# Earlier state products and another order of VectorE's work in a gated delta rule layer

**Profile.** One profiled execution on the slowest core, in us unless ns is written; L12 is line 12 of the kernel. 1 busy time (PEld: TensorE's weight loads), 2 busy tenths in 40 slices (PEclk: granted clock), 3 DMA queues, 4 the chain that ended last, 5 costly groups with the idle time before them and its releaser, 6 DMA issues.

```text
span 2850.7 us, 68597 instructions
## 1 busy us (share of the span) xinstructions
PE 2824.9 (99%) x25385; PEld 2750.1 (96%) x25385; DVE 1790.7 (63%) x2901; ACT 1437.1 (50%) x2205; POOL 132.5 (5%) x268
## 2 busy tenths in 40 slices
PE   8999999999999999999999999999999999999999
PEld 7999999999999999999999999999999999999999
DVE  7788888888875555555555444676655555554444
ACT  6666666766664444444444433665444444443443
POOL 1111111111110000000000000000000000000000
PEclk9999999999999999999999999999999999999999
DMA  7666666565665555555555555743555555555554
GB/s 227 189 186 192 196 188 202 165 201 175 188 192 180 193 184 179 181 180 180 181 178 183 178 183 180 218 150 128 179 178 180 181 178 183 177 181 180 182 181 149
DMA packets 521120, 519.15 MB, mean 182 GB/s; under 512 B 32127, under 2 KB 444200, under 8 KB 520664
## 3 DMA queue, kind: packets, MB, share of 16 engines
q1 hardware_dynamic: 519150, 510.29, 57.0%
q0 software_dynamic: 1152, 5.58, 0.6%
q10 hardware_dynamic: 594, 0.25, 0.0%
HBM read 492.06 MB, written 32.82 MB: 184 GB/s over the span
## 4 chain that ended last, share of the span: by engine, by line
PE 69%; ACT 0%; DVE 0%; issue 0%; DVEq 0%; ACTq 0%
PE bank L513 12%; PE bank L518 11%; PE bank L514 11%; PE upper L518 11%; PE upper L513 11%; PE upper L514 11%; PE upper L1042 0%; PE upper L1067 0%; PE upper L1053 0%; PE upper L1104 0%; DVE s_dec L2480 0%; PE upper L1043 0%; PE upper L1070 0%; ACT scores L827 0%; PE upper L1057 0%
## 5 line engine op out<-in xcount | busy, mean ns | idle before, releaser
L492 DVE TENSOR_TENSOR w_lo<-w_raw,w_hi 128x1024 fp32r<-128x1024 f32 x858 | 1050.7, 1225 | 916.7 <-ACT w_hi L485 907.9
L485 ACT ACTIVATE w_hi<-w_raw 128x1024 fp32r<-128x1024 f32 x858 | 908.6, 1059 | 1222.0 <-PE bank L518 684.0
L513 PE MATMUL bank<-h_hi,w_hi 128*128 128x264 f32 x3168 | 823.6, 294 | 2.3 <-ACT w_hi L485 1.3
L514 PE MATMUL bank<-h_lo,w_hi 128*128 128x264 f32 x3168 | 792.5, 284 | 0.0
L513 PEld LDWEIGHTS bank<-h_hi,w_hi 128*128 128x128 f32 x3168 | 596.4, 188 | 24.6 <-issue 8.8
L514 PEld LDWEIGHTS bank<-h_lo,w_hi 128*128 128x128 f32 x3168 | 597.3, 189 | 0.5
L518 PE MATMUL bank<-h_hi,w_lo 128*128 128x264 f32 x3168 | 450.3, 284 | 0.0
L518 PEld LDWEIGHTS bank<-h_hi,w_lo 128*128 128x128 f32 x3168 | 412.9, 188 | 0.0
L513 PE MATMUL upper<-h_hi,w_hi 128*128 128x264 f32 x1456 | 361.7, 285 | 0.0
L514 PE MATMUL upper<-h_lo,w_hi 128*128 128x264 f32 x1456 | 361.4, 284 | 0.0
L513 PEld LDWEIGHTS upper<-h_hi,w_hi 128*128 128x128 f32 x1456 | 274.2, 188 | 0.0
(11 more groups left out here) (446 smaller groups left out, 3622.7 us busy)
## 6 DMA issues: line engine op xcount, KB each, us to landing
w_raw<-in_w_gate_up_dram SPq DMA_DIRECT2D x704, 256.0 KB, 2.9
w_raw<-in_w_in_a_dram SPq DMA_DIRECT2D x388, 256.0 KB, 3.2
w_raw<-in_w_down_dram SPq DMA_DIRECT2D x352, 256.0 KB, 2.9
w_raw<-in_w_out_a_dram SPq DMA_DIRECT2D x128, 256.0 KB, 3.1
s_dec<-in_state_delta_dram SPq DMA_DIRECT2D x32, 512.0 KB, 6.1
out_dram<-s_dec SPq DMA_DIRECT2D x32, 512.0 KB, 5.2
w_raw<-in_w_q_b_dram SPq DMA_DIRECT2D x64, 256.0 KB, 3.1
w_raw<-in_w_o_b_dram SPq DMA_DIRECT2D x64, 256.0 KB, 2.9
```

What stands on the lines that cost most here:

```text
L485: nc.scalar.activation(w_hi[:, s % SPL, :], w_raw[:, s, :], ACT.Copy).then_inc(hi_ready, 1)
L492: ops.tensor_tensor(w_lo[:, s % SPL, :], w_raw[:, s, :], w_hi[:, s % SPL, :].bitcast(F32), ALU.subtract).then_inc(lo_ready, 1)
L513: nc.tensor.matmul(bank[bk][:, 0:T], high(t), xh, start=first, stop=False)
L514: nc.tensor.matmul(bank[bk][:, 0:T], high(t), xl, start=False, stop=False)
```

**Starting point.**

| what | value |
|---|---|
| median of three runs | 2856.97 us |
| profiled execution | 2852.48 us, span 2850.7 us |
| TensorE matmuls (PE) | busy 2824.9 us, 99% |
| VectorE (DVE) | busy 1790.7 us, 63% |
| ScalarE (ACT) | busy 1437.1 us, 50% |
| granted TensorE clock | 0.999 |

**Computes.**

```python
def gated_delta_recurrent(q, k, v, g, beta, S0):
    def token_step(S, xs):
        q_t, k_t, v_t, g_t, b_t = xs
        S = S * jnp.exp(g_t)[..., None, None]
        kv_mem = jnp.einsum('bhde,bhd->bhe', S, k_t)
        S = S + jnp.einsum('bhd,bhe->bhde', k_t, (v_t - kv_mem) * b_t[..., None])
        return S, jnp.einsum('bhde,bhd->bhe', S, q_t)
    ...
# prompt: the same rule in chunks, with the inverse of a triangular matrix per head and chunk
    t_mat = lax.linalg.triangular_solve(a_mat + eye, ...)
```

**Change tried.** In all turns but the last the state products run in step 13, behind the inverse's 64 level, into the idle bank; ScalarE copies them to SBUF (into PbT, which is not in use then), and TensorE waits for that copy before the bank's next unit. In VectorE's program the low half that stood behind step 16 stands behind step 17, the value convolution's steps stand in steps 18 (four) and 19 (two) instead of 16 to 19, and the decode query-key product and its copy move from steps 3 and 4 to step 5.

```diff
+            def state_products_out(G, src):
+                act.wait_ge(kq_pe, G + 1)
+                nc.scalar.activation(kq_rows[:, :, :], src[:, 0:2 * P], ACT.Copy).then_inc(dec_act, 1)
...
+                        if G is not None and g is not None and n == 14:
+                            state_products_out(G, idle_bank(1 - odd))
...
+            def state_products(G, out):
+                pe.wait_ge(s_loaded, 32 * G + 32)
+                pe.wait_ge(dec_padded, 5 * G + 5)
+                for r in range(2):
+                    for c in range(4):
+                        b, at = 4 * r + c, P * r + 32 * c
+                        m = nc.tensor.matmul(out[32 * c:32 * c + 32, 0:2 * P], kq_diag[:, at:at + 32],
+                                             s_dec[:, :, b, :], start=(r == 0), stop=(r == 1),
+                                             tile_position=(0, 32 * c))
+                m.then_inc(kq_pe, 1)
...
                     m.then_inc(inv_pe, 1)
+                    if not last:
+                        pe.wait_ge(unit_copied, 3 * (G + 1) + 1)
+                        state_products(G, idle_bank(G % 2))
                 elif n == 14:
...
-                    pe.wait_ge(s_loaded, 32 * G + 32)
-                    for r in range(2):
-                        for c in range(4):
...
-                    m.then_inc(dec_pe, 1)
+                    if last:
+                        state_products(G, B[1])
...
+                        if j == 8:
+                            pe.wait_ge(dec_act, 4 * G + 1)
...
-                    dve.wait_ge(dec_pe, 3 * G + 2)
+                    dve.wait_ge(dec_act, 4 * G + 1)
                     for h in range(2):
-                        stt(dec_d[:, h, :], B[1][:, h * P:(h + 1) * P], sc_eb[:, h, 2:3], dec_d[:, h, :],
+                        stt(dec_d[:, h, :], kq_rows[:, h, :], sc_eb[:, h, 2:3], dec_d[:, h, :],
...
-            CONV = {16: (2, 3), 17: (4, 5), 18: (6,), 19: (7,)}
+            CONV = {18: (2, 3, 4, 5), 19: (6, 7)}
...
-                        if n % 2 == 0 and n < 22:
+                        if n == 17 or n % 2 == 0 and n < 22 and n != 16:
                             split_lo(dve, ...)
```

More of the change, by code:

```diff
@@ L253, in yoco_step @@
                 vv = cacc[:, 2:4, :]
+                kq_rows = PbT[:, :, :].rearrange("p (h a) n -> p h (a n)", h=2)
                 dec_k = Pa[:, 0:2, :].rearrange("p a n -> p (a n)")
@@ L397, in yoco_step @@
         dec_pe = sem("dec_pe")
+        kq_pe = sem("kq_pe")
         dec_act = sem("dec_act")
@@ L1646, in silu_qk @@
                     act.wait_ge(dec_padded, 5 * G + 5)
-                    act.wait_ge(dec_pe, 3 * G + 1)
+                    act.wait_ge(dec_pe, 2 * G + 1)
                 nc.scalar.activation(qk[:, :, :], cacc[:, 0:2, :], ACT.Silu).then_inc(silu_done, 1)
@@ L1658, in decode_out @@
             def decode_out(G):
-                act.wait_ge(dec_pe, 3 * G + 3)
+                act.wait_ge(dec_pe, 2 * G + 2)
                 nc.scalar.activation(oT[:, :, NP:T], B[1][:, 0:2 * NB].rearrange("p (h b) -> p h b", h=2),
@@ L1759, in step @@
                     act.wait_ge(seq_act, 2 * G + 2)
-                    act.wait_ge(dec_act, 3 * G + 3)
+                    act.wait_ge(dec_act, 4 * G + 4)
                     after(act, on_scaled, G)
@@ L1786, in turn @@
                     for n in (2 * j, 2 * j + 1):
+                        if G is not None and g is None and n == 17:
+                            state_products_out(G, B[1])
                         if G is not None and n not in (4, 16):
                             step(G, n)
+                        if G is not None and g is not None and n == 14:
+                            state_products_out(G, idle_bank(1 - odd))
                         if n == 18 and g is not None:
@@ L1947, in full @@
                 return lambda m_, b: t[block(b), m_, block(b)]
+            def state_products(G, out):
[8 more added lines that the diff above has]
+                m.then_inc(kq_pe, 1)
             def step(G, n):
+                last = G == GROUPS - 1
                 inv = lambda s, k: pe.wait_ge(s, (9 if s is inv_act else 15) * G + k)
@@ L2103, in step @@
                     pe.wait_ge(seq_act, 2 * G + 2)
-                    pe.wait_ge(dec_act, 3 * G + 3)
+                    pe.wait_ge(dec_act, 4 * G + 4)
                     pe.wait_ge(seq_dve, 7 * G + 7)
@@ L2372, in step @@
                     tt(qdec[:, :, :], bc(qk[:, 0, P:2 * P], 1, 2), egR[:, :, :], ALU.mult).then_inc(qdec_ready, 1)
-                    after(dve, on_ss, G)
-                    tt(q_dot_k[:, :], qk[:, 0, NP:T], qk[:, 1, NP:T], ALU.mult).then_inc(dot_dve, 1)
                 elif 4 <= n <= 13 and n != 9:
@@ L2386, in step @@
                         plus(Fm, Pb)
-                        dve.wait_ge(dot_dve, 3 * G + 1)
-                        nc.vector.tensor_copy(s_hi[:, 0, T:T + NB], q_dot_k[:, :]).then_inc(dot_dve, 1)
                     elif n == 5:
@@ L2393, in step @@
                         plus(Fm, Pa)
+                        after(dve, on_ss, G)
+                        tt(q_dot_k[:, :], qk[:, 0, NP:T], qk[:, 1, NP:T], ALU.mult).then_inc(dot_dve, 1)
+                        dve.wait_ge(dot_dve, 3 * G + 1)
+                        nc.vector.tensor_copy(s_hi[:, 0, T:T + NB], q_dot_k[:, :]).then_inc(dot_dve, 1)
                     elif n == 6:
@@ L2438, in step @@
                     if n == 18:
-                        dve.wait_ge(dec_act, 3 * G + 1)
+                        dve.wait_ge(dec_act, 4 * G + 2)
                         for r in range(2):
@@ L2444, in step @@
                 elif n == 16:
-                    dve.wait_ge(dec_pe, 3 * G + 1)
+                    dve.wait_ge(dec_pe, 2 * G + 1)
                     nc.vector.tensor_copy(dec_k, B[0][:, 2 * P:3 * P]).then_inc(dec_dve, 1)
@@ L2459, in step @@
                             ).then_inc(dec_dve, 1)
-                    dve.wait_ge(dec_pe, 3 * G + 2)
+                    dve.wait_ge(dec_act, 4 * G + 1)
                     for h in range(2):
-                        stt(dec_d[:, h, :], B[1][:, h * P:(h + 1) * P], sc_eb[:, h, 2:3], dec_d[:, h, :],
+                        stt(dec_d[:, h, :], kq_rows[:, h, :], sc_eb[:, h, 2:3], dec_d[:, h, :],
                             ALU.mult, ALU.add).then_inc(dec_dve, 1)
                 elif n == 19:
-                    dve.wait_ge(dec_act, 3 * G + 2)
+                    dve.wait_ge(dec_act, 4 * G + 3)
                     stt(dec_dr[:, :, :], dec_d, d_rest, dec_dr[:, :, :].bitcast(F32), ALU.mult, ALU.add
```

**Estimate beforehand.** TensorE was taken to bound the kernel, busy 99% of the span. Waits of 0.5 and 0.25 us less 0.25 us saved gave a loss of 0.5 us a turn, 7.5 us in all: 2864 us, range 2851 to 2873 us.

**After the run.** The kernel needs nearly the same time, 0.23% more.

The changed kernel takes 2861.79 us (2861.0 to 2865.17), the kernel before beside it 2855.35 us (2852.65 to 2858.03): a ratio of 1.0023 with a 95% interval of 1.0016 to 1.003. It is slower by 6.4 us.

The account below looks back on a forecast made before the run.

Parts of the forecast that it names:

- a small loss: Whole kernel: predicted 2864 us, with a chance of 0.53 of being slower by over 0.2%.
- TensorE bounds the stage, so only its time and its waits count: Whole kernel: TensorE is busy 99% of the span, so only TensorE time saved and its new waits matter.
- The move saves 0.25 us a turn, by the pause ahead of the products: State products behind the 64 level: most of the 0.33 us entry pause goes, 15 x 0.25 = 3.8 us.
- The outer products wait about 0.5 us: Before the decode outer products: state update ends 1.0 us later against 0.74 us of slack, TensorE 0.25 us earlier.
- its 0.74 us of slack: Before the outer products: time from the state update's end at 513.62 to their loading at 514.36 us.
- The turn's start loses 0.2 to 0.3 us: At the normalised keys: VectorE ends the turn about 1 us later against 0.4 us of slack.
- The net of 0.5 us a turn, 7.5 us: Per turn: waits of 0.5 and 0.25 us less 0.25 us saved; 7.5 us in all.
- The other side, 2851 us if the lengthened convolution step shrinks: Step behind the low half shrinks from 1.27 to 0.43 us: no wait, 0.4 us a turn gained; faster, chance 0.17.

**Why the forecast of a small loss was right, and which term was off.**

**The main cause.** The change made VectorE late for TensorE once a turn. In the old place the state products gave VectorE 3.16 us between steps 17 and 18; moved, they leave it 1.90 us. The change also put the weight's low half and two convolution steps, which used to stand ahead of VectorE's wait for step 17's prompt product (it makes the second chunk's values from that), behind it. VectorE then idles 2.53 us for that product and works on from 512.04 us without an idle stretch until the last state update of the turn at 528.25 us, while TensorE waits for it in three places: 0.41 us before the decode outer products, 0.31 us before the first products with the normalised keys and 0.23 us before the values are turned, 0.95 us in the turn looked at. The move gives 0.28 us of it back. That is +0.68 us in this turn. In the mean of 15 it is +0.54 us, as the change also removes a wait that the kernel before had in every second turn. Putting only the low half back ahead of that product took most of the loss away (2856.0 us, a ratio of 1.0005 to the kernel before, 0.16 us a turn left of the 0.54), and taking VectorE's work away there, by cutting four convolution steps to 8 columns, gave 2851.1 us.

**TensorE bounds the stage, so only its time and its waits count: right.** The list of its waits names every term of the loss, and the waits that left the list are the gain.

**The move saves 0.25 us a turn, by the pause ahead of the products: right for that pause, too small for the whole.** The 0.33 us pause ahead of them is gone and the 0.41 us behind them stays; a turn has 0.28 us less for it. In the mean of 15 turns 0.40 us went. In every second turn of the kernel before VectorE stood still 0.8 to 1.0 us at the turn's start and TensorE waited 0.35 to 0.56 us for its weights in step 5, where the other turns have 0.14 us; the forecast did not see these waits, and they are gone. With VectorE's new order and the products in their old place they stay; with the products moved and VectorE's old order they are gone. Why is open. The Trainium skill's page "TensorEngine Tiling (Array Packing)", under "Key Properties", says that a change of the tiling mode drains TensorE. The trace agrees, and the pause goes with what is in flight: coming from full tiles with 256 columns in flight the loads stood 0.33 us, back to full tiles behind the products' own 256 columns they stood 0.41 us in both kernels, and coming from 64-row tiles with 64 columns they started within 0.07 us of the last load's end.

**The outer products wait about 0.5 us: right in size (0.41 us), wrong in what the loss is owed to.** The forecast laid it to the four convolution steps that now stand ahead of the state update. The update did come about 1 us later against TensorE, and of its 0.74 us of slack 0.63 us could be used, as the loads start 0.11 us behind the update when they wait for it. But with all six steps moved behind the update the outer products no longer waited, the turn's start waited 0.74 + 0.22 us instead, and the turn took 50.57 us against 50.59: no gain. What counts is all of VectorE's work between step 17's product and the next use of its results, not the order within.

**The turn's start loses 0.2 to 0.3 us: mis-sized, it lost 0.54 us.** The step that failed is the slack. The forecast took 0.4 us for the keys, from their end to the first matmul with them; but the weights of that matmul load 0.12 us before it, and when they wait they load 0.05 us behind the keys, so only 0.23 us could be used. VectorE came 0.55 us later behind the outer products, and the keys' wait was 0.31 us. The next use has no slack at all and was left out: the values are turned into a bank that VectorE's last state update must have read, and the loads for it stood 0.12 us behind that update in the kernel before as in the changed one. This costs the other 0.23 us. The view calls that wait "issue" and names no engine; that it is the state update is read from the times (it ends at 528.25 us, the loads start at 528.37 us) and from the semaphore in the program. In all VectorE was about 1 us late, as the forecast had it, and TensorE waited out nearly all of it.

**The net of 0.5 us a turn, 7.5 us: right, in part by luck**, as two errors of opposite sign. In the mean of 15 turns the waits were larger (0.94 instead of 0.75 us) and the saving was larger too (0.40 instead of 0.25 us); the net is 0.54 us a turn, 8.2 us in the profile, and the timed loss is 6.4 us.

**The other side, 2851 us if the lengthened convolution step shrinks:** it did not shrink. The four steps took 2.45 us, 0.7 us more than four of 0.43 us. With 0.85 us of that work taken away (four steps of 8 columns) the kernel did reach 2851.1 us, but beside 2854.3 us of the kernel before: the gain was 3.2 us, about half of the 6 us of that branch, with 0.17 us a turn of wait still at the values' turning.

**What neither part of the change shows alone.** The products' move with VectorE's old order took 2867.8 us (1.19 us of wait a turn in step 18), the new order without the move 2859.5 us, both together 2861.8 us. Beside the 2855.4 us of the kernel before, the new order takes back about half of what the move costs with the old one. By itself it costs 0.33 us a turn in the mean, and together with the move 0.94 us of waits, more than the 0.40 us that the change saves.

Left open: why VectorE stood still in every second turn of the kernel before, and whether an order exists that keeps the move's gain with all the work in place. With the low half put back the turn's start still waited 0.44 us and the kernel was level with the one before.

**What to carry to other kernels.**

When work is taken out from between a product and its consumer's consumer, the engine in the middle loses that time as cover: count its work from the product it waits for to the last result that TensorE needs in the turn, and compare the sum with TensorE's time over the same stretch. Moving pieces about behind the wait only moves the place where TensorE stands still; pieces have to go in front of it, into the idle time, and there only as much as ends before the product is there. Here the low half alone in front cost 0.13 us of wait a turn in step 18; with two convolution steps that wait for ScalarE beside it, it was 1.19 us. Read a slack to the weight load and not to the matmul, and take off the 0.05 to 0.12 us that lie between the releasing instruction's end and the load even when the load waits. After each change, add up the stretches of one turn between the same instructions of the bound engine: a term that vanishes in one row often turns up in the next.

**What the runs showed of the hardware.**

GpSimd's mask instruction and VectorE's instructions beside it hold each other up. In 14 of 16 turns of the kernel before, VectorE's low half starts 0.02 to 0.03 us behind GpSimd's instruction; the low half keeps its 1.22 us, GpSimd takes 2.14 us, and the next VectorE instruction ends only after GpSimd is done. That is a convolution step in the kernel before (1.27 instead of 0.48 us) and the decode right side when it stands there (1.05 instead of 0.47 us), and even with 8 columns each the four steps took 1.60 us. In one turn the low half starts 0.05 us behind, and it is the other way round: GpSimd takes 1.04 us, the low half 2.07 us, and the convolution step behind it has its 0.48 us. That turn of the kernel before:

```profile
110.07 1.04 POOL L1446 TENSOR_TENSOR NT<-masks,sc_b 128x512 f32<-128x512 f32 x1
```

```profile
110.12 2.07 DVE L492 TENSOR_TENSOR w_lo<-w_raw,w_hi 128x1024 fp32r<-128x1024 f32 x1
112.11 0.48 DVE L2292 SCALAR_TENSOR_TENSOR cacc<-craw,convw,cacc 128x264 f32<-128x264 f32 x1
```

With all convolution steps put last, GpSimd and VectorE:

```profile
515.18 2.14 POOL L1448 TENSOR_TENSOR NT<-masks,sc_b 128x512 f32<-128x512 f32 x1
```

```profile
515.20 1.22 DVE L494 TENSOR_TENSOR w_lo<-w_raw,w_hi 128x1024 fp32r<-128x1024 f32 x1
516.55 1.05 DVE L2489 SCALAR_TENSOR_TENSOR dec_dr<-Pb,masks,dec_dr 128x256 fp32r<-128x256 f32 x1
517.53 0.59 DVE L2494 SCALAR_TENSOR_TENSOR S<-S,egR,upper 128x128 f32<-128x128 f32 x2
```

The delay stays with the place, not with the instruction, and GpSimd's end at 517.32 us lies inside the lengthened record. The Trainium skill's page "GPSIMD Engine Reference", section "Specifications", says that GpSimd's SBUF interfaces are shared with VectorE and that they contend with VectorE instructions that have two SBUF inputs; these instructions have two, and the trace agrees. No run here moved GpSimd's work away; that one holds up the other is inferred from the times of the two cases above.
